# The gates' work placed earlier in the steps of a backward scan

### What does this kernel compute?

```python
def gla_chunkwise(q, k, log_f, v):      # chunks of 64 tokens
    def step(state, inp):
        qc, kc, gc, vc = inp
        b = jnp.cumsum(gc, axis=2)
        o_inter = jnp.einsum('bhtk,bhkv->bhtv', qc * jnp.exp(b), state)
        decay = jnp.exp(jnp.where(incl, b[:, :, :, None, :] - b[:, :, None, :, :], -jnp.inf))
        scores = jnp.einsum('bhtk,bhtsk->bhts', qc, decay * kc[:, :, None, :, :])
        o_intra = jnp.einsum('bhts,bhsv->bhtv', scores, vc)
        b_end = b[:, :, -1, :]
        new_state = (jnp.exp(b_end)[..., None] * state
                     + jnp.einsum('bhsk,bhsv->bhkv', kc * jnp.exp(b_end[:, :, None, :] - b), vc))
        return new_state, o_inter + o_intra
...
    n = rms_norm(h, norm_mix[l])
    proj = n @ w_in                     # fz_b, i_r, k_a, v_a, q_r among its columns
    qh = jax.nn.silu(q_r.astype(f32)) * (HG_KEY_DIM ** -0.5)
    f = lb + (1.0 - lb) * jax.nn.sigmoid(fz_b)
    k_b, lf_b = 1.0 - f, jnp.log(f)
    o_b = gla_chunkwise(qh[:, ::-1], k_b[:, ::-1], lf_b[:, ::-1], vh[:, ::-1])[:, ::-1]
```

### Which lines change?

One line of `weave` is changed. `spread(total, pieces, first, last)` deals `total` pieces out evenly over the numbers from `first` up to, not including, `last`. The gates' four pieces (logarithms; sums; references; decays) stood at the numbers 8, 10, 12 and 14 of the 15. In the steps after the first they now stand at 4, 5, 7 and 8. The norm's pieces for the next tile stay where they are: squares at 3 and 5, the sum on TensorE at 7, the root on ScalarE at 9, and the two halves of the scaling on VectorE at 11 and 13. The first step keeps the old order.

```diff
@@ weave @@
         others.append((prepare, spread({0: 4, 3: 3, 4: 3, 5: 3, 6: 4, 7: 4}.get(i, 0), N_P, 0, N_P if i else 6)))
-        others.append((gates(t), spread(N_G, N_P, 6, N_P)))
+        others.append((gates(t), spread(N_G, N_P, 3, 9) if i else spread(N_G, N_P, 6, N_P)))
         if t:
             others.append((norm(t - 1), spread(N_N, N_P, 2, N_P)))
         together(back(t), *others)
```

### Where does the old version spend its time?

The page is one execution under the profiler, slowest core; times in us unless marked ns, Lnnn a source line. Parts: engine busy times, 40 slices in busy tenths (PEclk is TensorE's granted clock), DMA queues, the critical chain, the costliest instruction groups (busy, mean ns, idle before and its releaser), DMA issues.

```text
span 2796.7 us, 39930 instructions; the slowest of 8 cores (2779.0 to 2796.7 us)
## 1 busy us (share of the span) xinstructions
PE 2366.2 (85%) x12217; PEld 1099.4 (39%) x12448; DVE 1575.9 (56%) x2458; ACT 1353.8 (48%) x2295; POOL 69.4 (2%) x188
## 2 busy tenths in 40 slices
PE   2688886579599979997999799989998999899996
PEld 1344443234244334443444344334443444444443
DVE  1777765734654475457555754565457555755351
ACT  2666664524644454545354535453545364536231
POOL 0000000010000100000000000000000000000000
PEclk9889988599799999998999999989999999899998
DMA  8545537496477665454545554455445544453553
GB/s 193 135 137 142 142 103 162 113 217 175 96 187 186 181 162 189 131 152 118 188 131 153 124 191 131 149 130 187 137 136 142 176 147 123 128 181 119 120 154 98
DMA packets 161947, 417.19 MB, mean 149 GB/s; under 512 B 25296, under 2 KB 48592, under 8 KB 159568
## 3 DMA queue, kind: packets, MB, share of 16 engines
q1 hardware_dynamic: 149936, 373.13, 44.4%
q0 software_dynamic: 11808, 41.49, 9.4%
HBM read 378.98 MB, written 77.07 MB: 163 GB/s over the span
## 4 chain that ended last, share of the span: by engine, by line
PE 63%; DVE 15%; issue 9%; ACT 6%; DMA 6%; DVEq 0%; SPq 0%; ACTq 0%; POOL 0%; POOLq 0%
PE ps L485 54%; DVE sb_BQ L1238 2%; PE ps L577 2%; DVE sb_nT L1214 2%; ACT L841 2%; PE ps L692 2%; PE ps L494 1%; DMA sb_mring<-wscr 1%; DVE sb_h L1214 1%; DMA sb_mring<-wall 1%; PE ps L523 1%; DVE sb_W L1307 1%; DVE sb_X L1389 1%; DVE sb_MT L1223 1%; DMA sb_rsF<-pos 1%
## 5 line engine op out<-in xcount | busy, mean ns | idle before, releaser
L485 PE MATMUL ps<-sb_nF,sb_fring 128*128 128x512 bf16 x2753 | 660.7, 389 | 15.8 <-DMA sb_fring<-wscr 7.3
L485 PE MATMUL ps<-sb_nT,sb_mring 128*128 128x512 bf16 x2263 | 532.4, 386 | 48.8 <-DVE sb_nT L1214 33.7
L485 PEld LDWEIGHTS ps<-sb_nF,sb_fring 128*128 128x128 bf16 x2816 | 277.8, 100 | 349.2 <-issue 41.4
L485 PEld LDWEIGHTS ps<-sb_nT,sb_mring 128*128 128x128 bf16 x2304 | 226.5, 99 | 328.8 <-issue 70.0
L485 PE MATMUL ps<-sb_act,sb_fring 128*128 128x512 bf16 x1373 | 325.5, 385 | 6.8 <-POOL sb_act L1710 4.4
L841 ACT ACT_TABLE_LOAD x178 | 228.4, 1283 | 37.0 <-PE ps L494 32.5
L1499 DVE TENSOR_TENSOR sb_act<-sb_cv,ps 128x510 bf16<-128x510 f32 x176 | 120.2, 683 | 177.5 <-ACT sb_cv L1130 138.3
L485 PEld LDWEIGHTS ps<-sb_act,sb_fring 128*128 128x128 bf16 x1408 | 138.0, 99 | 166.1 <-issue 17.6
L1019 ACT ACTIVATE sb_PT<-ps 128x512 bf16<-128x512 f32 (+1 forms) x192 | 100.9, 585 | 140.8 <-PE ps L679 140.7
L1130 ACT ACTIVATE sb_cv<-sb_cv 128x510 f32<-128x510 f32 x176 | 111.9, 636 | 87.1 <-DVE sb_cv L1490 86.4
L877 ACT CAST sb_S<-sb_W 128x512 bf16<-128x512 f32 x128 | 79.2, 618 | 149.5 <-DVE sb_W L1307 137.5
(11 more groups left out here) (186 smaller groups left out, 2978.5 us busy)
## 6 DMA issues: line engine op xcount, KB each, us to landing
sb_mring<-wscr SPq DMA_DIRECT2D x154, 512.0 KB, 4.0
sb_fring<-wscr SPq DMA_DIRECT2D x154, 512.0 KB, 3.8
sb_fring<-wscr SPq DMA_DIRECT2D x112, 352.0 KB, 3.1
sb_mring<-gvscr SPq DMA_DIRECT2D x64, 512.0 KB, 4.5
sb_h<-x SPq DMA_DIRECT2D x28, 1024.0 KB, 10.1
sb_fring<-wall POOLq DMA_DIRECT2D x38, 512.0 KB, 7.3
out<-sb_h SPq DMA_DIRECT2D x14, 1024.0 KB, 9.8
sb_mring<-wall POOLq DMA_DIRECT2D x22, 512.0 KB, 9.4
```

The source lines that it names most:

```text
L485: ins = pe.matmul(ps, wt[:, o:o + 128], rhs(k), start=start and k == 0, stop=stop and k == nk - 1)
```

### What were the times without the change?

| what | value |
|---|---|
| time, median of 3 (lowest to highest) | 2859.32 us (2800.98 to 3053.55) |
| time of the profiled execution | 2797.72 us |
| its span on the slowest core | 2796.7 us (all cores: 2779.0 to 2796.7) |
| TensorE busy (its weight loads) | 2366.2 us, 85% (1099.4 us, 39%) |
| VectorE busy | 1575.9 us, 56% |
| ScalarE busy | 1353.8 us, 48% |
| ScalarE table loads | 178, 228.4 us busy |
| mean granted TensorE clock, all cores | 0.925 to 0.928 of full speed |
| steps 1 to 7 of the backward pass (92.19 to 459.17 us) | 366.98 us |

### What did the forecast say?

The prediction took VectorE to set the pace of a backward step (36.45 us busy of 47.87). Seven steps at 5.2 us gave 36 us, plus 6 in the last: 42 us off 2797.7, about 2756 us, range 2724 to 2800.

### Faster or slower?

Run time went down by 1.1%.

The changed kernel took 2765.09 us in the median (2763.5 to 2781.88, 4 runs); the ratio to the kernel before, run beside it, is 0.9889 with a 95% interval of 0.985 to 0.9928, so it is 1.1% faster. The profiled executions, 2797.72 us before and 2765.79 us after, show the same 1.1%.

What follows compares the result with a forecast made beforehand.

Steps and rivals of the forecast that it cites:

- waits for the decays (1.37 us) and for the key projection (1.49 us): At the boundary between backward steps, VectorE's waits for ScalarE's decays and for the key projection were both to go.
- the wait for the second key transposes: In each backward step, VectorE's 2.98 us wait for the second key transposes was to stay.
- about 3 us of other waits: In a middle backward step, some 3 of VectorE's 8.6 us of other waits were to go.
- Leaving the table loads out of the sum: ScalarE loses two of four table loads a step, 1.28 us each; counted as nothing, since ScalarE isn't the limit.
- 5.2 us a step: Gain in each of seven backward steps from VectorE's shorter waits, less about 0.7 us for a new wait.
- The new wait for the first logarithm: In each touched backward step, VectorE would newly wait for the logarithms, estimated at about 0.7 us.
- Together 42 us, and 2797.7 becomes about 2756: Whole kernel: 36 us from seven backward steps plus 6 us in the last, 1.5% off the time.
- 5.2 and 11.2: Gains counted for the last two backward steps: 5.2 us each, with 6 us more in the last.
- 15.11 us for ScalarE's wait: Last backward step: the decays stop standing behind a copy that waits 15.11 us for a store; 6 us counted.
- strongest way to no gain: Decays and logarithms stall the scan on ScalarE every step, later weight loads wait as before: about 2798 us, or 2810.

### Why was the prediction right in direction and wrong in size?

The forecast was 2756 us, 42 us or 1.5% under the profiled 2797.72 us; the measured change is 1.1% (ratio 0.9889, 0.985 to 0.9928), 31.9 us between the two profiled spans. The forecast figure was counted from the profiled execution; set against the median of 2859.32 us it reads as 3.6%, over three times what the kernel gained. That median, of three runs that spread from 2800.98 to 3053.55 us, was no base for this sum, and the forecast of an absolute time beside it was a fault: it should have been a ratio.

**The main cause of the gain.** VectorE's serial order sets a step of the backward pass, so its waits for TensorE lengthen the step. The sums and references now run while TensorE has projections to do; TensorE's idle time at the boundary fell from 8.43 to 1.50 us, and a middle step from 47.41 to 43.02 us with VectorE's busy time as good as the same (36.45 and 36.12 us). With the gates in front of the norm but late in the step, so that the decays were hidden and the sums were not, the kernel came to 0.9976 of the time before: that placing gives a quarter of a per cent, the early place the rest of 1.1%. That run moves logarithms, sums, references and decays together, so the share of each is not shown.

**Right:** VectorE's waits for the decays (1.37 us) and for the key projection (1.49 us) went, the wait for the second key transposes stayed (2.88 to 2.98 us), and about 3 us of other waits were to go: those for the transposes, score blocks and intra-chunk matmuls fell by 3.2 us. Leaving the table loads out of the sum was right as well: the change takes away 14 of ScalarE's table loads, and with all 14 put back the ratio was 0.9882 (0.9853 to 0.9911). The Trainium skill ("ScalarE: Activation LUTs", What ACT_TABLE_LOAD costs) gives 1283 ns for the load and about 1380 ns more for a drain at every switch. Here the load is 1.28 us and agrees; the drain doesn't show: in the changed kernel a load at 129.96 us, right behind an operation of ScalarE that ended at 129.94, is followed by the next operation at 131.26 us.

**Mis-sized: the step.** 5.2 us a step were forecast; the first five of the seven came to 3.3 to 4.4 us. The new wait for the first logarithm was put at 0.7 us and measured 1.74 us in a middle step, and 2.56 to 3.35 us in the last five steps, in which ScalarE also prepares the memory's keys and values. ScalarE has a copy, a state copy and a table load in front of the logarithms. Its full size was not on the path: with VectorE's sums moved later by one piece, and all else in place, it vanished and a step was 0.7 us shorter, as VectorE waited 1.23 us for TensorE in its stead.

**The step that failed: "Together 42 us, and 2797.7 becomes about 2756".** The pass did end 43.4 us sooner, but that the total matched was luck, as two errors cancelled: less than forecast in the plain steps, and 8.1 and 15.9 us in the last two, where 5.2 and 11.2 had been counted. In the last step the forecast took 15.11 us for ScalarE's wait; that is how long the store was under way, and ScalarE itself stood 7.33 us of it. VectorE's wait for its last keys fell from 18.47 to 6.06 us. And the sum took a lead at the end of a pass for a lead at the end of the kernel. Of the 43.4 us, 7.3 were gone at the first forward references. What starts the forward pass is not only the scan: its first four weight loads are issued when TensorE is through with its last step, and that moment came 22.7 us sooner (428.52 to 405.86 us), not 44. Before, TensorE had been through 25 us ahead of the last keys, and loads and stores went on in that pause; now the last keys began 4 us after the loads were issued, with the forward pass's first pieces beside them. One store of the scan's output held ScalarE for over 15 us. Taking that wait away with more buffers changed nothing (ratio 0.989); TensorE then waited 6.27 us for a load. Issuing the first two loads at the start of the last step and not at its end brought the turn, from the last keys of the backward pass to the first references of the forward pass, from 53.5 to 45.6 us, against 46.2 before the change, at the price of a last step 3.5 us longer. And with the old order in the last step alone the kernel took 0.9893 of the time before (0.9856 to 0.993), as with the new one within the interval, though its last keys came 14 us later in that step. The forecast's strongest way to no gain named the later weight loads, but tied them to stalls of the scan on ScalarE in every step that would eat up the whole gain; of those only the wait for the first logarithm came near, and every step still got shorter.

That a store on one queue is held up while loads on another run fits the Trainium skill ("DMA: Bandwidth & Descriptors", Queues, rings and completion order): each DMA engine goes round-robin between the queues it has work for, packet by packet. The runs show the effect and not the arbitration: ScalarE's wait was 15.35 us beside four weight loads (14.2 to 16.5 us on the eight cores), and 8.19 us when two of them had gone earlier (0.8 to 9.4 us). Other transfers on the store's own queue ran in the same time, and no run took them away.

**Open:** on the two slowest cores another 5 us of the lead went between the first forward references and the end; in the medians of the eight cores it is 1.4 us (35.6 to 34.2 us). The weight loads of the first forward tile are waited for there both before and after, and no run isolated it. Nor is it shown how much the kernel would gain if the turn kept its old length.

### What carries over to other kernels?

When one engine works through a serial order and another waits for the end of it, put what doesn't feed the other engine next where that engine still has work queued; moving it just in front of the critical piece gains little. Before adding up what a stage wins, find what starts the next stage besides the chain: a load that is issued by another engine's progress moves by that engine's lead, here 22.7 us where the chain's lead was 44. A wait that is shown on one engine may hide another behind it, so remove it in a run before counting it.

### What did the runs show that was not expected?

TensorE's granted clock in a middle step rose from 0.86 to 0.92. After 8.42 us of idle time the first 16 projections had taken 6.57 us, 0.41 each, at a granted clock of 0.54, which is mostly the lower level (1.2 GHz); after 1.50 us of idle time they took 3.61 us, 0.23 each, at 1.00, the upper one (2.4 GHz). Part of it is lost again in the middle of the step, where TensorE now stops several times while VectorE does the sums: the 8 matmuls of the norm's sum took 3.57 us at 159.37 us, where the granted clock was 0.50, and 1.89 us before. VectorE's order sets the step, so neither shows in full in the time. A small part can be read off: in the step of the kernel before whose first projections took 6.57 us, VectorE waited 1.35 us for the first key transposes behind them; in that kernel's next step, where they took 5.09 us, it didn't wait, nor does it in the changed kernel. So through this wait 0 to 1.35 us of what a step won comes from TensorE's clock; for the other waits no run parts the clock from the order of work. The other surprise is that a placing which was 14 us worse at the end of the backward pass was no slower for the kernel, within 0.4% either way.
